# Quarters of both u and q with each input tile, and another order of the first two weight loads

### What does this kernel compute?

```python
def rms_norm(x, w):
    xf = x.astype(jnp.float32)
    y = xf * lax.rsqrt(jnp.mean(xf * xf, axis=-1, keepdims=True) + EPS) * w.astype(jnp.float32)
    return y.astype(x.dtype)

xn = rms_norm(h, norm_w)                 # h: 16 meta + 2048 prompt rows, and 128 decode rows, of 1024
proj = xn @ w_in
u_a, z_a, q, k, v, o, z_b, i_pre, f_pre = jnp.split(proj, cuts, axis=-1)
...                                      # pooling of u_a, mLSTM of q, k, v with gates i_pre, f_pre
y = jnp.concatenate([y_a, y_b], axis=-1).astype(h.dtype) @ w_out
return h + y, pool_rows, state
```

### Which lines change?

While tiles come, u and q of the first two token blocks (eight tiles) are both made in quarters, each after its tile; the rest of the blocks keep their kind and come in a plain order. The first u weights are asked for without a wait for tile 0, q's (and wg, the gate weights, behind them in the same queue) when tile 1 has landed; before, all three were asked for when tile 0 had. ScalarE's order of squares and emptied banks is set anew, and some gate products stand elsewhere.

```diff
--- before.py
+++ after.py
@@ -138,8 +138,7 @@
 
 def units_all_load():
 
-    a = [u for b in LOAD_BL for u in units_load(b)]
-    return a[0:7] + [a[8], a[7]] + a[9:]
+    return [u for b in LOAD_BL for u in units_load(b)]
 
 
 def units_u(g):
@@ -662,21 +661,22 @@
             if AT[i] == 17:
                 ins.then_inc(*tick("pe_gate"))
 
-        def pe_quarter(pe, n):
+        def pe_quarter(pe, x, n):
 
             pe.wait_ge(*due("dve_xnT", ORDER[n]))
             if n == 0:
-                w_ready(pe, "u", 0)
+                w_ready(pe, x, 0)
+            b, part = divmod(n, 4)
             for row in range(2):
-                use = ("u", row, 0)
-                if n == 0:
+                use = (x, row, b)
+                if part == 0:
                     pe_claim(pe, use)
-                wt = wslot[W_SLOT[("u", 0)]]
+                wt = wslot[W_SLOT[(x, 0)]]
                 for k in range(8):
-                    ins = pe.matmul(out=ps[:, bank_of[use], 128 * n:128 * n + 128], lhsT=wt[:, k, 128 * row:128 * row + 128],
+                    ins = pe.matmul(out=ps[:, bank_of[use], 128 * part:128 * part + 128], lhsT=wt[:, k, 128 * row:128 * row + 128],
                                     rhs=xnT[:, k, 128 * n:128 * n + 128], start=(k == 0), stop=(k == 7))
-                if n == 3:
-                    ins.then_inc(*tick("pe_u", row, 0))
+                if part == 3:
+                    ins.then_inc(*tick(f"pe_{x}", row, b))
 
         def pe_block(pe, use):
 
@@ -688,28 +688,49 @@
             u = units_all_load()
             pe_tile(pe, ORDER[0])
             pe_tile(pe, ORDER[1])
-            for n in range(4):
-                pe_tile(pe, ORDER[n + 2])
-                pe_quarter(pe, n)
-            for n in range(4):
-                pe_gate(pe, ORDER[n])
+            pe_quarter(pe, "u", 0)
+            pe_tile(pe, ORDER[2])
+            pe_quarter(pe, "u", 1)
+            pe_gate(pe, ORDER[0])
+            pe_tile(pe, ORDER[3])
+            pe_quarter(pe, "u", 2)
+            pe_quarter(pe, "q", 0)
+            pe_quarter(pe, "q", 1)
+            pe_quarter(pe, "q", 2)
+            pe_tile(pe, ORDER[4])
+            pe_quarter(pe, "u", 3)
+            pe_quarter(pe, "q", 3)
+            pe_gate(pe, ORDER[1])
+            pe_gate(pe, ORDER[2])
+            pe_tile(pe, ORDER[5])
+            pe_quarter(pe, "u", 4)
+            pe_quarter(pe, "q", 4)
+            pe_gate(pe, ORDER[3])
             pe_tile(pe, ORDER[6])
+            pe_quarter(pe, "u", 5)
+            pe_quarter(pe, "q", 5)
             pe_gate(pe, ORDER[4])
-            slots = {7: (2, 3), 8: (3, 4), 9: (4, 5), 10: (5, 6), 11: (6, 8), 12: (8, 10), 13: (10, 12), 14: (12, 13), 15: (13, 14),
-                     16: (14, 15), 17: (15, 20)}
-            for n in range(7, 18):
+            pe_tile(pe, ORDER[7])
+            pe_quarter(pe, "u", 6)
+            pe_quarter(pe, "q", 6)
+            pe_gate(pe, ORDER[5])
+            pe_tile(pe, ORDER[8])
+            pe_quarter(pe, "u", 7)
+            pe_quarter(pe, "q", 7)
+            pe_gate(pe, ORDER[6])
+            slots = {9: (8, 9), 10: (9, 11), 11: (11, 12), 12: (12, 12), 13: (12, 13), 14: (13, 14), 15: (14, 15), 16: (15, 16), 17: (16, 20)}
+            for n in range(9, 18):
                 pe_tile(pe, ORDER[n])
                 a, b = slots[n]
-                for x in u[a:b - 1]:
+                for x in u[a:b]:
                     pe_block(pe, x)
-                if n == 17:
-                    pe_gate(pe, ORDER[16])
-                    pe_gate(pe, ORDER[17])
-                else:
+                    if n == 17 and x == u[a]:
+                        pe_gate(pe, ORDER[16])
+                        pe_gate(pe, ORDER[17])
+                if n < 17:
                     pe_gate(pe, ORDER[n - 2])
-                    if n == 16:
-                        pe_gate(pe, ORDER[15])
-                pe_block(pe, u[b - 1])
+                if n == 16:
+                    pe_gate(pe, ORDER[15])
 
         def gcol(half):
             return ps[:, 4, 0:144].rearrange("p (c e) -> p c e", e=8)[:, :, 4 * half:4 * half + 4]
@@ -1618,14 +1639,15 @@
         def scalar_program(act):
             act.wait_ge(*due("dve_const", "half"))
             act.activation(out=rst[:, 79:80], in_=mhalf[:, :], func=AF.Square)
-            for n in range(9):
+            for n in range(6):
                 act_tile(act, ORDER[n])
             u = units_all_load()
-            behind = {1: 9, 2: 10, 3: 11, 4: 12, 5: 13, 7: 14, 9: 15, 11: 16, 12: 17}
+            behind = {1: (6, 8), 3: (8, 14), 7: (14, 16), 8: (16, 17), 10: (17, 18)}
             for i in range(20):
                 act_unit(act, u[i])
                 if i in behind:
-                    act_tile(act, ORDER[behind[i]])
+                    for n in range(*behind[i]):
+                        act_tile(act, ORDER[n])
             act_gates1(act)
             for u in (("sprev", 0), ("sprev", 1), ("utok", 0)):
                 act_unit(act, u)
@@ -1736,8 +1758,8 @@
             dve_last_norm(dve, 1)
 
         def gpsimd_program(pool):
-            pool.wait_ge(*x_landed(ORDER[0]))
             load_w(pool, "u", 0)
+            pool.wait_ge(*x_landed(ORDER[1]))
             load_w(pool, "q", 0)
             pool.dma_start(out=wg[:], in_=wgt.rearrange("p (k c) -> p k c", c=8)).then_inc(*land("wg"))
             pool.wait_ge(*due("dve_const", "half"))
```

### What did one profiled run look like?

The page is one execution under the profiler, slowest core; times in us unless marked ns, Lnnn a source line. Parts: engine busy times, 40 slices in busy tenths (PEclk is TensorE's granted clock), DMA queues, the critical chain, the costliest instruction groups (busy, mean ns, idle before and its releaser), DMA issues.

```text
span 689.6 us, 16146 instructions; the slowest of 8 cores (685.2 to 689.6 us)
## 1 busy us (share of the span) xinstructions
PE 659.8 (96%) x4673; PEld 386.9 (56%) x4673; DVE 408.3 (59%) x931; ACT 297.4 (43%) x627; POOL 210.1 (30%) x404
## 2 busy tenths in 40 slices
PE   1799999999999999999999999999999989999995
PEld 1665544444444566766567666667657645555542
DVE  3573635548357466666666566566664557666753
ACT  3563542333423355555555555555555423333321
POOL 2241000000000245443444443444444424333221
PEclk9999999999999999999999999999999999999999
DMA  8999315015012134353466433475435975766552
GB/s 208 297 221 149 49 32 91 18 22 86 17 33 77 31 78 106 120 129 103 99 139 148 118 103 98 94 162 119 130 93 111 183 190 196 232 192 207 166 183 92
DMA packets 51108, 84.86 MB, mean 123 GB/s; under 512 B 4142, under 2 KB 39346, under 8 KB 51010
## 3 DMA queue, kind: packets, MB, share of 16 engines
q1 hardware_dynamic: 45554, 64.41, 31.1%
q0 software_dynamic: 5472, 19.42, 18.6%
HBM read 75.83 MB, written 27.85 MB: 150 GB/s over the span
## 4 chain that ended last, share of the span: by engine, by line
PE 91%; DMA 5%; issue 1%; DVE 1%; ACT 1%; SPq 0%; DVEq 0%; POOL 0%; POOLq 0%; ACTq 0%
PE ps L833 49%; PE ps L1495 16%; PE ps L1175 7%; DMA yT<-xp 3%; PE ps L866 2%; PE ps L1373 2%; PE ps L1311 2%; PE ps L1302 2%; PE ps L853 2%; DMA C_sample<-reg_a 2%; PE ps L1179 1%; PE ps L1209 1%; PE ps L1456 1%; PE ps L1299 1%; PE ps L651 1%; DMA xnT<-xp 1%
## 5 line engine op out<-in xcount | busy, mean ns | idle before, releaser
L833 PE MATMUL ps<-xnT,wslot 128*128 128x512 bf16 (+2 forms) x1712 | 362.8, 361 | 0.5 <-issue 0.4
L833 PEld LDWEIGHTS ps<-xnT,wslot 128*128 128x128 bf16 x1712 | 156.5, 98 | 155.6 <-issue 1.7
L1495 PE MATMUL ps<-wslot,yT 128*128 128x512 bf16 x544 | 121.9, 379 | 1.7 <-DVE xnT L1511 1.7
L1430 POOL TENSOR_TENSOR stt<-stt,mhalf 128x1 f32<-128x1 f32 x68 | 38.9, 572 | 220.9 <-DVE stt L1423 220.9
L1495 PEld LDWEIGHTS ps<-wslot,yT 128*128 128x128 bf16 x544 | 52.4, 98 | 60.0 <-issue 2.1
L1466 DVE SCALAR_TENSOR_TENSOR yT<-ps,mh,yT 128x128 bf16<-128x128 bf16 x136 | 41.3, 345 | 72.6 <-PE ps L1456 72.6
L1261 POOL TENSOR_SCALAR reg_g<-reg_a,Wf 128x256 bf16<-128x256 bf16 x64 | 66.5, 1039 | 4.1 <-ACT reg_a L1195 3.4
L1175 PE MATMUL ps<-wslot,xnT 128*128 128x256 bf16 x464 | 60.1, 272 | 0.0
L556 POOL DMA_DIRECT2D wslot<-wi x28 | 16.3, 585 | 126.4 <-PE ps L878 68.1
L1175 PEld LDWEIGHTS ps<-wslot,xnT 128*128 128x128 bf16 x464 | 45.0, 98 | 15.8
L1060 DVE TENSOR_TENSOR_SCAN yT<-reg_a 128x2448 f32<-128x2448 f32 x6 | 31.5, 5258 | 31.5 <-ACT reg_a L947 31.2
(11 more groups left out here) (193 smaller groups left out, 882.7 us busy)
## 6 DMA issues: line engine op xcount, KB each, us to landing
wslot<-wi POOLq DMA_DIRECT2D x28, 512.0 KB, 8.9
reg_a<-sC SPq DMA_DIRECT2D x52, 256.0 KB, 3.6
C_sample<-reg_a SPq DMA_DIRECT2D x52, 256.0 KB, 2.4
yT<-xp SPq DMA_DIRECT2D x16, 512.0 KB, 12.8
xnT<-xp SPq DMA_DIRECT2D x16, 512.0 KB, 5.3
y_prompt<-xnT SPq DMA_DIRECT2D x16, 512.0 KB, 5.6
wslot<-wo POOLq DMA_DIRECT2D x8, 512.0 KB, 9.6
reg_j<-sC SPq DMA_DIRECT2D x12, 256.0 KB, 4.6
```

Source lines behind the costliest of these rows:

```text
L833: ins = pe.matmul(out=ps[:, bank, 0:n], lhsT=wt[:, k, f0:f0 + 128], rhs=xnT[:, k, c0:c0 + n], start=(k == 0), stop=(k == 7))
L1430: pool.tensor_tensor(out=s[:, 11:12], in0=s[:, 10:11], in1=mhalf[:, :], op=ALU.pow).then_inc(*tick("pool_pow", i))
L1495: ins = pe.matmul(out=ps[:, bank, :], lhsT=yT[:, ic, c0:c0 + 128], rhs=wt[:, o0:o0 + 512], start=(ic == 0), stop=(ic == 15))
```

### How fast was the old version?

| what | before |
|---|---|
| time, median of 3 | 691.27 us (691.08 to 691.35) |
| the profiled execution's own time | 691.22 us |
| its span, slowest core (core 3); all cores | 689.6 us; 685.2 to 689.6 us |
| PE busy | 659.8 us (96%) |
| DVE, ACT, POOL busy | 408.3, 297.4, 210.1 us |
| chain that ended last: PE, DMA | 91%, 5% |
| granted clock, by core | 0.995 to 0.998 |
| DMA share, 5 to 45 us | 0.95 to 1.09 |
| a gate product (8 matmuls of 8 columns), start to next start | 0.20 us |
| a block of 512 tokens (8 matmuls) in the chain | 1.73 us |

### What was predicted before the run?

TensorE was taken to bound the input phase, with VectorE setting the pace behind tile 9: tile 9 at 39.3 us, u12 at 47.4, end at 64.9 against 65.13. That gave 0.2 us less, 691.0 us, between 688.6 and 694.2.

### What happened to the run time?

Slower: a run takes 2.0% more time than it did.

The changed kernel takes 705.42 us (median of 5, 704.19 to 706.55) against 691.35 us of the kernel before on the same chip: ratio 1.0203, 95% interval 1.0188 to 1.0218. It is 14.1 us slower. The experiments ran on other chips, each beside the kernel before (medians 692.08 us, and 692.29 us for the last two), so small differences between kernels are also given by their ratios to it. The ratios leave out the executions in the chip's slower state (one of the kernel before on either chip, one each of two experiments); the medians keep them.

The account below looks back on a forecast made before the run.

Parts of the forecast that it names:

- a lead at tile 9: Input phase: tile 9 is through at 39.3 us; what was won ahead is spent in a new 3.6 us TensorE gap behind it.
- The sum of the prediction: Input phase: u12 starts at 47.4 us, then 17.0 us and half of a microsecond, ending at 64.9 against 65.13 us.
- q and wg should land near 20.5 us: Weight loads ahead of the first gate product: issued some 4 us later, landing near 20.5 us; the least certain term.
- About 17.0 us and some 1.7 us for the clock, tile 9 through at 39.3: First gate to tile 9: quarters 12.5 us, transpositions 3.0, gates 1.4, together about 17.0, plus 1.7 for the lower clock.
- 8.1 us for VectorE, then u12: Tiles 9 to 13: VectorE needs 8.1 us against about 4.5 of TensorE; u12 starts at 47.4 us.
- 17.0 us and half of a microsecond for the clock: From u12 to the input phase's end: eight blocks, four transpositions, seven gates, 17.0 us, plus half a microsecond of clock loss.
- The strongest way to the other side, 693.5 us: Slower case: wg lands at 23 us or later, holding tile 3, or ScalarE holds a bank; slower by over 0.2%: chance 0.32.

### Why was the prediction wrong?

The forecast was 691.0 us, between 688.6 and 694.2; the kernel takes 705.42 us. It had the right places (an early gate product that waits, a stretch behind tile 9, the small one of 16 rows, where VectorE sets the pace) and the wrong balance. It let a lead at tile 9 pay for the gap behind it: 39.3 us with four more blocks done would have been 3.1 us ahead of the kernel before. There was no lead but a lag of 3.0 us, and what followed cost 11.8 us.

The sum of the prediction ends the input phase at 64.9 us; it ended at 79.91, 15.0 us later. Of these, 4.5 us were lost up to the start of the first gate product, 1.7 from there to tile 9, 4.3 from tile 9 to u12 (the first block of the third token block), and 4.6 from u12 to the end.

**The main cause.** The new order of TensorE's work, with ScalarE's order changed beside it. The kernel before with only the new weight loads takes 691.51 us; the changed kernel with the old loads 705.50. So the loads are worth nothing, although they move the first transposition from 9.3 to 15.7 us, and the 14 us come from the new orders of TensorE and ScalarE. Within TensorE's order the largest shown part lies behind tile 9. u and q of two token blocks have been made in quarters by then, and between tiles 9 and 13 only small blocks are left. The first block of the third token block stands right behind tile 13, and the first of the fourth right behind tile 17, each waiting for VectorE's product of that very tile (2.15 and 1.69 us), and each then runs at a low clock. With only these later blocks moved one tile back the kernel takes 699.7 us (5.7 less). With q's second token block kept whole for the tiles behind 9, and ScalarE's order fitted to it, it takes 698.7 us (6.7 less). The two edits overlap in the same waits and are not to be added.

**"q and wg should land near 20.5 us."** The gate weights wg landed at 24.7 us, and this step failed. It took the landing to follow the request, and it did not. In the kernel before wg was asked for at 6.76 us and landed at 24.6; in the changed kernel at 13.15 and 24.7; in the changed kernel with the old loads at 7.51 and 25.4. Over all cores of these three it landed at 23.7 to 26.3 us. The request also came later than assumed: q's 7.1 us later than before (12.63 against 5.49 us) and not some 4, because it waits for tile 1, and ScalarE could start on that tile at 12.2 us and not at 9.1; in the kernel before with only the new loads it was 12.4 us. The gate product ahead of tile 3 then held TensorE for 3.26 us. With that product alone moved behind tile 4 the kernel takes 703.0 us, 2.4 us less (3.2 by the ratios to the kernel before).

**"About 17.0 us and some 1.7 us for the clock, tile 9 through at 39.3."** From the gate to tile 9 it took 20.5 us, to 45.47. The sum of the work was right, within a few tenths (28 quarters at 0.44 are 12.3 us and not 12.5). The clock's share was too small: the 64 quarter matmuls behind the gap took 5.99 us where they take 3.74 at the full clock, with the gate product moved. One wait of 1.00 us for a bank was not in the sum, though the prediction names it as a way to the slower side. ScalarE empties that bank only behind two squares.

**"8.1 us for VectorE, then u12."** From tile 9 to u12 it took 12.4 us, and this step failed too. VectorE's own times were as forecast (0.74 and 1.22 us a tile). What failed was to treat TensorE as always ready in between. It paused for 2.49 us in the middle of tile 11's transpositions, with nothing waited for, so VectorE stood idle for 2.68 us behind it, and the clock fell: 0.50 from 52 us on, a tile's eight transpositions 0.81 us start to start where 0.44 is usual. The pause and its clock are some 3 us: from tile 9 to the end of the phase the three cores with a pause of 2.2 us or more take 34.2 to 34.5 us, the other five 31.2 to 32.0. What the pause is stays open.

**"17.0 us and half of a microsecond for the clock."** From u12 to the end of the phase it took 22.05 us. u12 took 3.37 us at the lower clock and not 1.73; and the step missed that no block stands between tile 17 and the first block that needs it, where the kernel before has one: 1.69 us of gap and again a slow block (2.84 us to its successor). Both are visible in the diff.

**"The strongest way to the other side, 693.5 us."** It named a wg that lands at 23 us or later, or a bank that ScalarE holds, and both came: wg at 24.7 us, the wait for the bank 1.00 us. Its price of 2.5 us is near what the gate's place measured alone (2.4 us, or 3.2 by the ratios), but that is less than a quarter of the 14.1 us.

What stays open: the two kernels with kept or later blocks are still about 7 and 8 us above the kernel before. In the first, the slowest core shows a lag of 4.5 us at tile 9, a pause of 2.21 us and a block at the lower clock. The edits were not tried together, nor was ScalarE's new order by itself; the one wait of TensorE that ScalarE ends in this phase is the 1.00 us for the bank.

### What carries over to other kernels?

Work that waits for nothing is a reserve. If an engine is full from some point on, finishing blocks earlier gains nothing by itself, and it takes the blocks away that covered the pace of the slower engine behind. Count, for each input tile, the work that stands behind it against the slowest stage's time for a tile (here 1.97 us of VectorE), and do not put the first use of a tile right behind that tile. Price each new gap of TensorE at its length and at the lower clock behind it: here 9.1 us of gaps came with 5.7 us of slower work. And read when a load lands under full queues from the trace before; an earlier or later request did not shift wg's landing here.

### What did the runs show of the hardware?

**The clock after a gap.** The granted clock was 0.50, 1.2 GHz, in 25 to 30 us, after an idle time of 3.26 us, and again from 52 to 58 us, after a pause of 2.49 us and across a gap of 2.15 us with short work between the two. A 512-column block then took up to 3.4 us instead of 1.73. The Trainium skill, "TensorE: Matmul & The Clock Gate", Part 1 on the HAM clock gate, says that the gate knows just two levels, half and full. The stretches here agree: 0.50 or 1.00, and values between only where a stretch spans a change (0.93 in 30 to 35 us).

**A landing that the request does not move.** The 16 KB of wg, behind q's weights in the same queue, took 17.8 us to land when asked for at 6.76 us, 11.5 when asked for at 13.15, and 17.9 when asked for at 7.51. The DMA share was 0.91 to 1.05 from 5 to 25 us in the changed kernel. By how much the load ahead of it in the queue, or the tiles beside it, set this was not tested.

**Pauses at fixed places of the program.** In the changed kernel six cores show a pause of 1.1 to 2.7 us (and one of 0.3) that nothing in the profile ends, all at the same matmul, the 443rd by the records. With the old loads it is 2.2 to 3.8 us there, on six cores. Others come 117 matmuls earlier, at the 326th, on all eight cores when the first gate product is moved (1.5 to 2.6 us). 117 matmuls with as many weight loads and some waits are about 256 instructions. In the kernel before such pauses are 0.3 to 0.4 us, on three cores; there blocks of 512 columns take 8.65 of the 14.67 us that TensorE is busy between 35.52 and 50.58 us.

The Trainium skill, "Runtime: NRT & Kernel Launch", on instruction fetch mechanics, says that an engine's instructions are fetched in blocks of 256 over a DMA queue of its own while the block before runs, and that this is mostly hidden. The spacing agrees; if these pauses are such fetches, the fetch is not hidden here, where small matmuls use up a block in some 6.5 to 8 us while the DMA engines are full. No run shows that link: taking later weight loads out of the way left the pause as it was. Nor is the pause the main cause: core 2 of the changed kernel has none at that place and still ends the phase at 76.50 us, against 64.23 us before.
